# First weight blocks read as float32 beside the tokens, and a first projection computed by parts

## What was changed

The fourteen first loads (eight token tiles and six weight blocks) go into SyncE's queue in a fixed order; these weight blocks arrive as float32 in the space of `H` and are cast by ScalarE or VectorE. 48 matmuls of ones run on TensorE ahead of the first transpose. The first projection works on a group of six blocks by parts of the tokens, as tiles arrive. Later projections split the second half of their first two blocks at token 896. The last two output tiles of the convolution are computed between the first products of the MLP. The scheduler runs twice: the second pass knows when the first one expected DMA transposes, and moves loads with time to spare behind them. There is an eighth slot for weight blocks, one more tile in each half is transposed by TensorE in place of a DMA, and the very last tile is finished in narrower pieces.

```diff
-XT_YIELD = 9.0
+XT_YIELD = 14.0
+XT_AHEAD = 30.0
...
+    def plan(self):
+        base = [list(op.deps) for op in self.ops]
+        self.expect = []
+        for last in (False, True):
+            for op, d in zip(self.ops, base):
+                op.deps = list(d)
+                op.held = False
+            self.eng_ops = {e: [] for e in ENGINES}
+            self.schedule()
+            if not last:
+                self.expect = sorted(op.ready for op in self.ops if op.is_dma and op.stream[0] == "xt")
...
                             if asked and o.lst - t > XT_YIELD and t >= min(asked):
                                 t = max(t, landed + XT_TIME + 1.0)
+                            if o.lst - t > XT_AHEAD:
+                                k = bisect(self.expect, t)
+                                if k < len(self.expect) and self.expect[k] < max(t, dma_free) + o.xfer / RATE + 1.0:
+                                    t = self.expect[k]
...
-NSM = 7
-O_DMA = (0, 1, 2, 3, 4, 5)
+NSM = 8
+O_DMA = (0, 1, 2, 3, 4)
...
-G0 = 7
+G0 = 8
+G_START = 6
...
+        def end_columns(tt, slot):
+            for c0 in (0, 256):
...
+                        ins = e.matmul(psum[bk][:, 0:256], H[:, kc, tt * 128:(tt + 1) * 128],
+                                       wbig[slot][:, kc, c0:c0 + 256], start=(kc == 0), stop=(kc == 15))
...
+                P.add("dve", lambda e, z=z, bk=bk: e.tensor_tensor(z, z, psum[bk][:, 0:256], op=ALU.add),
...
+        def end_ln(tt):
...
+            for i in range(4):
+                P.add("dve", lambda e, i=i: e.bn_stats(st[s][:, i, :], z[:, i * 256:(i + 1) * 256]), reads=[keys[i]],
+                      writes=[("st", s, i)], cost=0.35)
...
-        def f_phase(blocks, evac):
+        def f_phase(blocks, evac, meanwhile=()):
             for gi, grp in enumerate(f_groups(len(blocks), G0)):
                 slots = {i: use_sm(blocks[i]) for i in grp}
                 for tb in range(2):
+                    opened = {}
+                    if gi == 0 and tb == 1:
+                        for i in grp[:2]:
+                            opened[i] = next_bank()
+                            part_F(slots[i], opened[i], 512, 896)
+                        flush_T()
                     for k, i in enumerate(grp):
-                        bk = gemm_F(slots[i], tb)
+                        if i in opened:
+                            bk = opened[i]
+                            part_F(slots[i], bk, 896, 1024)
+                        else:
+                            bk = gemm_F(slots[i], tb)
                         evac(i, tb, bk, gi == 0 and tb == 0)
...
+                        if gi == 0 and tb == 0:
+                            if k < len(meanwhile):
+                                meanwhile[k]()
+                            elif k - len(meanwhile) < 4 and k > 0:
+                                flush_T(keep=max(0, len(pend_T) - 1))
...
+        def f_start(blocks, evac):
+            groups = f_groups(len(blocks), G_START)
+            slots = first
...
+            for tt in range(2):
+                cast_x(0, tt)
+                transpose()
+            early = [next_bank(), next_bank(), next_bank()]
+            cast_x(0, 2)
+            part_F(slots[0], early[0], 0, 256)
+            transpose()
+            cast_x(0, 3)
+            part_F(slots[1], early[1], 0, 256)
+            for i in range(2):
+                part_F(slots[i], early[i], 256, 384)
+            transpose()
+            part_F(slots[2], early[2], 0, 384)
...
+            for tt in range(4, NT):
+                for k, i in enumerate(groups[0]):
+                    part_F(slots[i], fb[k], tt * 128, tt * 128 + 128)
...
+        first = []
+        for kind, i in (("x", 0), ("x", 1), ("w", 0), ("x", 2), ("w", 1), ("x", 3), ("w", 2), ("w", 3), ("x", 4),
+                        ("w", 4), ("w", 5), ("x", 5), ("x", 6), ("x", 7)):
+            if kind == "x":
+                load_x(0, i, xfer=0.36)
+            else:
...
+                P.add("sp", lambda e, i=i: e.dma_start(out=raw_w(i), in_=wsm_ap[SM_BASE["a_u"] + i]),
+                      writes=raw_keys(i), is_dma=True, stream=("wr", i), cost=0.45, xfer=0.36)
+                P.either([("act", lambda e, i=i, slot=slot: e.activation(
+                    out=wsm[slot][:].rearrange("p a b -> p (a b)"), in_=raw_w(i), func=AF.Copy), 1.06, False),
+                          ("dve", lambda e, i=i, slot=slot: e.tensor_copy(
+                              wsm[slot][:].rearrange("p a b -> p (a b)"), raw_w(i)), 0.7, True)],
+                         reads=raw_keys(i), writes=[("ws", slot)])
...
+        warm(48)
...
-                    for tt in range(4, NT):
+                    for tt in range(4, 6):
                         t_b(tt, "normal")
...
+                    meanwhile = [lambda: t_b(6, "normal"), lambda: t_b(7, "normal")]
...
-                load_ln_consts(l * 2 + 1)
...
-                    f_phase([SM_BASE[f"w1_{l}"] + fh * 16 + fc for fc in range(16)], evac_h)
+                    f_phase([SM_BASE[f"w1_{l}"] + fh * 16 + fc for fc in range(16)], evac_h, meanwhile)
+                    meanwhile = ()
+                    if fh == 0:
+                        load_ln_consts(l * 2 + 1)
...
+                            if ending and cb == 1:
+                                end_columns(tt, s01[1])
+                                continue
```

More of the change, by code:

```diff
@@ L28, with bisect @@
 XT_TIME = 3.2
-XT_YIELD = 9.0
+XT_YIELD = 14.0
+XT_AHEAD = 30.0
+def bisect(xs, t):
+    return sum(x < t for x in xs)
 class Op:
     __slots__ = ("eng", "fn", "is_dma", "stream", "idx", "eidx", "deps", "succ", "cost", "xfer", "table",
-                 "waits", "signal", "sig_val", "dma_val", "lst", "fin", "known", "alts", "start", "held")
+                 "waits", "signal", "sig_val", "dma_val", "lst", "fin", "known", "alts", "start", "held", "ready")
     def __init__(self, alts, is_dma, stream, xfer, table):
@@ L201, in schedule @@
             op.start = s
+            op.ready = ready_at[op.idx]
             if op.is_dma and s > max(free[e], ready_at[op.idx]) + 0.3 and s > PACE_FROM:
@@ L253, in finalize @@
     def finalize(self):
-        self.schedule()
+        self.plan()
         known = {e: {} for e in ENGINES}
@@ L368 @@
 KEEP_O = 3
+KEEP_B = 2
 GROUPS = ((0, 2), (2, 2), (4, 2), (6, 2))
@@ L445, in build_nc @@
         pend_T = []
-        todo_x = []
         def next_bank():
@@ L469, in use_big, with load_x @@
             return slot
-        def load_x(h, tt, queue="sp"):
+        def load_x(h, tt, queue="sp", xfer=0.52):
             r0 = (h * NT + tt) * 128
             P.add(queue, lambda e: e.dma_start(out=xres[:, tt, :], in_=x_ap[r0:r0 + 128, :]),
-                  writes=X_(tt), is_dma=True, stream=("xr", tt, queue), cost=0.7, xfer=0.52)
+                  writes=X_(tt), is_dma=True, stream=("xr", tt, queue), cost=0.45, xfer=xfer)
         xb_plan = []
@@ L511, in load_ln_consts, with do_T, tr @@
             load_row(lnc[:, 1, :], ["lnc_b"], (4 + idx) * 1024, "lncb")
+        def do_T(xs, tt, bks):
+            def tr(e):
+                ins = None
+                for c in range(8):
+                    ins = e.matmul(psum[bks[c // 4]][:, (c % 4) * 128:(c % 4 + 1) * 128],
+                                   xb[xs][:, c * 128:(c + 1) * 128], ident[:], start=True, stop=True)
+                return ins
+            P.add("pe", tr, reads=[xb_keys[xs], "ident"], writes=[("ps", bks[0]), ("ps", bks[1])], cost=0.5)
+            for q in range(2):
+                P.add("act", lambda e, q=q: e.activation(
+                    out=xT[:, 4 * q:4 * q + 4, tt * 128:(tt + 1) * 128],
+                    in_=psum[bks[q]][:].rearrange("p (c t) -> p c t", c=4), func=AF.Copy),
+                    reads=[("ps", bks[q])], writes=[("xT", tt, q)], cost=0.6)
         def flush_T(keep=0, upto=NT):
@@ L515, in flush_T @@
                 xs, tt = pend_T.pop(0)
[L516 to L529, removed]
+                do_T(xs, tt, (next_bank(), next_bank()))
         def emit_ln(h, tt, mode, on_pe):
@@ L568, in emit_ln, with mm @@
                     dma_T(xs, tt)
+        def end_columns(tt, slot):
+            for c0 in (0, 256):
+                bk = next_bank()
+                def mm(e, c0=c0, bk=bk):
+                    ins = None
+                    for kc in range(16):
+                        ins = e.matmul(psum[bk][:, 0:256], H[:, kc, tt * 128:(tt + 1) * 128],
+                                       wbig[slot][:, kc, c0:c0 + 256], start=(kc == 0), stop=(kc == 15))
+                    return ins
+                P.add("pe", mm, reads=[("wb", slot, q) for q in range(4)] + [("H", kc, tt) for kc in range(16)],
+                      writes=[("ps", bk)], cost=8 * GEMM)
+                z = xres[:, tt, 512 + c0:768 + c0]
+                P.add("dve", lambda e, z=z, bk=bk: e.tensor_tensor(z, z, psum[bk][:, 0:256], op=ALU.add),
```

(136 more changed lines are left out.)

## What the kernel has to compute

```python
D_MODEL, BATCH, SEQ, DEPTH = 1024, 8, 2048, 2
D_GATE, GMLP_BLOCK, A_GROUPS, D_FF = 2048, 128, 8, 4096

def spatial_gating_mixer(x, w_in, b_in, v_g, v_b, w_s, b_s, w_out, b_out):
    h = jax.nn.gelu(x @ w_in + b_in, approximate=False)          # (B,S,2*D_GATE)
    u, v = h[..., :D_GATE], h[..., D_GATE:]
    v = layer_norm(v, v_g, v_b)
    v = v.reshape(bsz, seq // GMLP_BLOCK, GMLP_BLOCK, A_GROUPS, A_GROUP_DIM)
    w = jnp.where(mask[None], w_s, jnp.zeros_like(w_s))          # block-causal
    v = jnp.einsum('gts,bnsgc->bntgc', w, v) + b_s.T[None, None, :, :, None]
    y = u * v.reshape(bsz, seq, D_GATE)
    return y @ w_out + b_out

def short_conv_mixer(x, w_in, conv_w, w_out):
    b_gate, c_gate, h = split(x @ w_in, 3)
    h = causal_depthwise_conv3(c_gate * h, conv_w)
    return (b_gate * h) @ w_out

def squared_relu_mlp(x, w1, w2):
    return jnp.square(jax.nn.relu(x @ w1)) @ w2

def reference(x, ...):
    for i in range(DEPTH):      # layer 0: spatial gating, layer 1: short convolution
        x = layer_norm(alpha * x + mix(x), ln_g[i, 0], ln_b[i, 0])
        x = layer_norm(alpha * x + squared_relu_mlp(x, mlp_w1[i], mlp_w2[i]), ln_g[i, 1], ln_b[i, 1])
    return x
```

## The kernel as it stood

| | |
|---|---|
| median of 3 runs | 1502.54 us (1501.29 to 1504.94) |
| profiled execution: its own time, and its span | 1510.99 us, 1509.5 us |
| span of the cores 0 to 3, granted clock | 1496.9 to 1501.5 us, 0.997 to 0.999 |
| span of the cores 4 to 7, granted clock | 1508.2 to 1509.5 us, 0.990 to 0.991 |
| TensorE busy | 1484.6 us (98%) |
| VectorE, ScalarE, GpSimd busy | 626.3, 560.7, 268.4 us |
| TensorE's waits for casts of the first tokens | 14.3 us |
| TensorE's waits behind normalizations | 2.7 us (twice, the longest 1.4 us) |

### Profiler output for the unedited kernel

How to read it: one execution, slowest core, us unless ns; L and a number is a source line. 1 busy time by engine, 2 the same in 40 slices (tenths; PEclk the granted TensorE clock), 3 DMA queues, 4 the chain that set the end, 5 groups by cost and what they waited for, 6 DMA issues and landing times.

```text
span 1509.5 us, 20646 instructions; the slowest of 8 cores (1496.9 to 1509.5 us)
## 1 busy us (share of the span) xinstructions
PE 1484.6 (98%) x7160; PEld 681.7 (45%) x7160; DVE 626.3 (41%) x1062; ACT 560.7 (37%) x907; POOL 268.4 (18%) x468
## 2 busy tenths in 40 slices
PE   6999999999999999999999999999999999999997
PEld 3444444444444444444444454444444444444443
DVE  1068850200876850201632798111047679111047
ACT  3345156045122265055064542730732223730720
POOL 2227311111011111011011561210200111200100
PEclk9999999999999999999999999999999999999999
DMA  8968658889159498086479665984842876850402
GB/s 182 147 134 164 151 96 142 133 144 133 38 92 146 79 152 131 24 125 106 73 153 165 122 159 100 145 133 83 138 72 49 123 122 107 138 85 1 64 28 84
DMA packets 101925, 168.38 MB, mean 112 GB/s; under 512 B 50872, under 2 KB 50872, under 8 KB 101824
## 3 DMA queue, kind: packets, MB, share of 16 engines
q0 software_dynamic: 49104, 126.11, 53.4%
q1 hardware_dynamic: 52720, 40.96, 11.2%
HBM read 254.86 MB, written 8.39 MB: 174 GB/s over the span
## 4 chain that ended last, share of the span: by engine, by line
PE 98%; DMA 1%; ACT 0%; issue 0%; DVE 0%; POOL 0%; DVEq 0%; ACTq 0%; POOLq 0%
PE ps L612 48%; PE ps L584 48%; PE ps L777 1%; DMA xres<-x 1%; PE ps L521 1%; PE ps L600 0%; ACT t L937 0%; ACT xT L526 0%; DVE scrB L552 0%; POOL wsm L457 0%; DVE xball L493 0%; DVE st L537 0%; DVE xres L956 0%; ACT H L941 0%; ACT xball L562 0%
## 5 line engine op out<-in xcount | busy, mean ns | idle before, releaser
L584 PE MATMUL ps<-xT,wsm 128*128 128x512 bf16 x2816 | 624.2, 382 | 2.7 <-ACT rs L541 2.7
L612 PE MATMUL ps<-wbig,H 128*128 128x512 bf16 x2816 | 618.1, 380 | 0.0
L584 PEld LDWEIGHTS ps<-xT,wsm 128*128 128x128 bf16 x2816 | 276.6, 98 | 337.5 <-issue 22.8
L612 PEld LDWEIGHTS ps<-wbig,H 128*128 128x128 bf16 x2816 | 274.9, 98 | 327.3 <-issue 8.9
L937 ACT ACTIVATE t<-ps 128x512 f32<-128x512 f32 x256 | 152.8, 597 | 333.6 <-PE ps L584 333.1
L457 POOL DMA_DIRECT2D wsm<-wsm x192 | 103.4, 540 | 514.2 <-PE ps L584 413.1
L951 DVE SCALAR_TENSOR_TENSOR xres<-xres,ps 128x512 f32<-128x512 f32 x64 | 44.0, 688 | 361.6 <-PE ps L612 361.6
L941 ACT ACTIVATE H<-t 128x512 bf16<-128x512 f32 x248 | 156.4, 631 | 22.4
L465 POOL DMA_DIRECT2D wbig<-wbig x120 | 65.7, 547 | 532.4 <-PE ps L584 217.7
L956 DVE TENSOR_TENSOR xres<-xres,ps 128x512 f32<-128x512 f32 x64 | 43.8, 685 | 271.2 <-PE ps L612 271.2
L612 PE MATMUL ps<-wbig,xT 128*128 128x512 bf16 x512 | 119.1, 382 | 0.0
(11 more groups left out here) (76 smaller groups left out, 556.8 us busy)
## 6 DMA issues: line engine op xcount, KB each, us to landing
wbig<-wbig POOLq DMA_DIRECT2D x120, 512.0 KB, 7.0
wsm<-wsm POOLq DMA_DIRECT2D x192, 256.0 KB, 5.7
xres<-x SPq DMA_DIRECT2D x20, 512.0 KB, 5.6
lnc<-rows SPq DMA_DIRECT2D x17, 512.0 KB, 6.6
out<-scrB SPq DMA_DIRECT2D x16, 512.0 KB, 2.7
xres<-xball POOLq DMA_DIRECT2D x8, 512.0 KB, 7.3
xres<-scrA POOLq DMA_DIRECT2D x8, 512.0 KB, 4.9
xres<-x POOLq DMA_DIRECT2D x4, 512.0 KB, 17.8
```

What stands on the lines that cost most here:

```text
L584: ins = e.matmul(psum[bk][:], w[kc], xT[:, kc, tb * 512:(tb + 1) * 512], start=(kc == 0), stop=(kc == 7))
L612: ins = e.matmul(psum[bk][:], src[:, kc, tt * 128:(tt + 1) * 128], wbig[slot][:, ent0 + kc, :], start=(kc == 0 and opened is None), stop=( ...
```

## A guess before measuring

TensorE was taken to bound the kernel, busy for 1484.6 of 1509.5 us. Gains 6.5 + 2 + 0.7 less costs 1.9 gave 7.3 us, so 1495 us, between 1488 and 1500.

## Measured

The edit hardly moved the run time (+0.32%).

Run beside each other on the same chips, the kernel after takes 1.0032 times as long as the one before (95% interval 1.0018 to 1.0046), which is 4.8 us more; its undisturbed executions took 1506.89 to 1510.42 us, those of before 1501.16 to 1505.91. In some executions of either kernel one half of the chip runs at a lower clock; they are left out of every ratio here.

What follows compares the result with a forecast made beforehand.

Steps and rivals of the forecast that it cites:

- When the fourteen first loads are in: Start: each 0.52 MB block takes 2.0 us at 259 GB/s; the last of the fourteen is in at about 32 us.
- What is left behind the last tile: Start, after the last tile: cast, transpose and copy 2.5 us (estimate), then six blocks on 128 tokens 2.9 us.
- The ten blocks behind: First projection: ten blocks at 3.45 us, ending it near 72 us, not 78.6, a gain of 6.5 us.
- The prediction's own way to the slower side: Next stage waits for weights, DMA engines full 60 to 80 us; late loads every layer; about 1508 us; slower: 0.06.
- The clock: Start: gain can be 8 us, not 6.5, if the ones keep the clock up and the queue runs faster.
- The convolution's last tiles and the end: Moving two output tiles removes about 2 of 2.7 us lost to normalization; the kernel's end loses about 0.7 us.
- Split products: Products split in nine phases cost about 1 us.
- The tile more on TensorE in each half: One more tile on TensorE in each half costs 0.9 us.

## Review

### Why the prediction was wrong

The prediction was 1495 us, 7.3 us faster, and the kernel is 4.8 us slower. The main cause is the start: the first stage ends 9.6 us later (the first matmul of the next stage, median of eight cores, at 86.7 us against 77.1), because four weight loads in GpSimd's queue go out at 2.0 to 4.3 us with nothing to hold them, and share the DMA engines with the queue of tokens and first blocks. The kernel after with all its transposes on TensorE, which costs some 17 us, took 1524.36 us. All variants named here do their transposes so. With the old start put back and every other part of the change kept, it took 1515.74 us. With the new start kept and those four loads held until the last token tile was in, it took 1519.24 us, for then large loads stood ahead of the small blocks that are needed next; with two more of the large ones moved behind these blocks, it took 1515.87 us.

That explains why the kernel is slower, but not why the forecast gain is missing: with the loads put right the next stage begins at 76.3 us, only 1.3 us ahead of the 77.6 with the old start, and the time is the same (1515.87 against 1515.74 us). The prediction had 32 us for the last landing, 5.4 us for what is left behind it and 34.5 us for the ten blocks that follow, 72 us in all. On the profiled core of the kernel after these are 38.8, 13.1 and 35.8 us, 87.7 in all: the late loads cost 6.8 us of the difference, the work left behind the last tile 7.7 us, the ten blocks 1.3 us.

- **When the fourteen first loads are in.** The prediction took 2.0 us for each, from a rate of 259 GB/s (what all queues of the core moved together), and had the last in at 32 us. The rate was not too high: with the four weight loads held back the queue moved 306 GB/s, and the last tile's cast began at 27.9 us. What failed is that the prediction counted the fourteen alone. With four more loads in another queue, 3.1 MB to be read, the fourteen got 133 GB/s up to 24 us, and the last cast began at 38.8. The Trainium skill says in "DMA: Bandwidth & Descriptors", section "Queues, rings and completion order", that each DMA engine goes round between the queues it has work for, a packet at a time. The traces agree that the queues share, 133 GB/s with work in a second queue and 306 GB/s without; the single packets they don't show. So one queue keeps order among its own loads only.
- **What is left behind the last tile.** The prediction had 2.5 us for cast, transpose and copy and 2.9 us for six blocks on 128 tokens. From the last cast to the end of the products of the first six blocks it is 13.1 us (38.84 to 51.93), and 13.2 us in the kernel with the four loads held, where the cast came 11 us earlier. Tokens 4 to 7 aren't worked off as they land: the products of the first 512 tokens stand ahead of them in TensorE's order and wait for blocks 3 to 5, so that the parts of all four tiles, 192 matmuls at some 60 ns, are left for the end. Before that, from 16 to 40 us, TensorE was idle for some 7 of 24 us. This term was short by 7.7 us, the largest error of the sum; an order that works the tiles off as they land was not tried.
- **The ten blocks behind.** The prediction had 34.5 us of pure work; it was 35.8 us, with a wait of 1.0 us for a block. With the four loads held the parts of the first six blocks ended 10.8 us earlier, and 5 to 6 us of it were lost again: TensorE waited 3.05 us for block 8, which stood behind large weight loads, and at a granted clock that had fallen to 0.50 the next 36 matmuls took 10.87 us instead of 7.8. The prediction's own way to the slower side, an earlier stage that waits for its weights behind full DMA engines, is of this kind, but it looked for it in the next stage. Its figure for that, about 1508 us, lies near the measured times by luck: it had loads coming late in every layer too, and behind the start the kernel gains.
- **The clock.** The prediction said that the matmuls of ones could keep the clock up and, with a faster queue, be worth up to 1.5 us. They do raise it: the second set of eight transposes takes 0.61 us instead of 1.01. Then TensorE waits 5.5 us for the third tile, the granted clock reads 0.50, and eight transposes take 1.01 us again. So the clock was at its lower level of 1.2 GHz when the first products came. Without the ones the kernel took the same time, 1524.47 against 1524.36 us. The Trainium skill, "TensorE: Matmul & The Clock Gate", section "What's actually happening", has the slow clock as the default that activity lifts. The traces agree: the 48 matmuls of ones and the eight transposes behind them take 110 ns and more each, the next eight 76 ns, and the clock falls while TensorE then waits for loads.
- **The convolution's last tiles and the end.** Right, or nearly: 2 us were forecast for the waits behind normalizations and 3.0 were gained (1.5 at each convolution, by the start of the phases), 0.7 us were forecast for the end and 0.6 gained (7.85 us behind the last matmul before, 7.2 after). Split products were priced at 1 us in nine phases; one whole phase of sixteen blocks takes 55.39 us against 55.35, so nine cost some 0.4 us. The tile more on TensorE in each half was priced at 0.9 us; in the first half the projection that takes over this tile's transpose lasts 56.64 us against 56.82, as a wait of 0.5 us for a DMA transpose went with it.

The rest gains 4.8 us by the measured times (9.6 lost at the start, 4.8 at the end) and 3.6 us by these terms. That is no contradiction: the interval of the measured ratio is 2.7 to 6.9 us, so the rest gains 2.7 to 6.9. On the median core instead of the slowest, the kernel after takes 1504.2 us, and the one before, in the executions run beside the variants, 1498.0 us; by that the rest gains 3.4 us. What stays open is why, in the profiled execution of the kernel before, stretches with a granted clock of 0.93 to 0.97 cost some cores 2 us and more, while the one after has none past 60 us; whether that comes of the change was not tried.

### What to carry to other kernels

A plan in time is only kept where an instruction waits for something: look in the trace for loads without a wait ahead of time, since a DMA in a second queue takes its share of the engines as soon as it is issued, however late its data is needed (here the queue that mattered fell from 306 to 133 GB/s). Keep loads in the order of need in one queue, or hold the later ones on the landing of the earlier. Then look at what the held loads now stand in front of: the wait can move to the next small block. And before a stage is priced by the arrival of its last input, count the work that its program order leaves for after that arrival.

### What was not expected of the hardware

The granted clock reads 1.00 in the first 24 us of a kernel without the ones, though the matmuls there run at half speed: 428 ns for 512 columns in the kernel before, 1.01 us for eight of 128. With the ones the column shows a fall between 8 and 12 us (0.87, then 0.50); without them it first shows one between 24 and 32 us (0.83, then 0.74). So in these traces, ahead of the first change in the column, the duration of a matmul tells the clock, and the column doesn't.

SyncE itself is held up while the loads it has issued are slow: issuing the last three token loads took 11.93 us after the change, and 2.58 us with the four other loads held back. That its queue is full at that point is likely, but not shown.
